# Four weight units per buffer, loaded by every fourth partition, in a hybrid layer on eight cores

## The chip, the cores and the metric

The kernel runs as one program on the 8 cores of one Trainium2 chip. Cores 0 to 3 are on one die, cores 4 to 7 on the other. The time is device microseconds of the slowest core. Every core reads all the weights from memory and computes its own 32 of the 256 tokens; no core waits for another.

## The reference

One transformer layer on 272 tokens (16 learned ones ahead of 256), width 2048, all in float32. Cut to its matrix products:

```python
xn = rmsnorm(h, g_pre_mix)
z = xn @ w_in + b_in                     # q, k, v, gates, o, aq, ak, av, ga, gb
hm = mlstm_chunkwise(mq, mk, mv, mi, log_sigmoid(mf))
ya = headnorm(hm) * mh_norm * sigmoid(mo)
yb = swa_sink_attention(aq, ak, av, sinks)
y = (sigmoid(ga) * (ya @ w_a) + sigmoid(gb) * (yb @ w_b)) @ w_out
h = h + rmsnorm(y, g_post_mix)
u = conv3(rmsnorm(h, g_pre_ffn) @ w_up) + conv_b
h = h + rmsnorm((gelu(u_gate) * u_val) @ w_down, g_post_ffn)
```

## The kernel before

**Units.** All weights are cut into 280 units of 1 MB (128 partitions of 8 KB: four tiles of 512 columns of one matrix). `order()` lists them in the order in which TensorE takes them: `q`, `aq`, `akv`, `k` and `mo` mixed (units 0 to 51), then `ga`, `gb`, `wb`, `v`, `wa`, `wo`, from unit 148 `up` and from 236 `dn`. TensorE goes through them in this order in one loop, `unit(u)` for most, `attention_weights(u)` and `key_weights(u)` for 12 of them. Before it touches a unit it waits for `full(u)`, the semaphore of that unit's transfer. Its eight matmuls (or fewer, or up to 64 small ones) take the unit from `raw` as the moving operand; line 1017 is that of most units, 1014 that of `dn`, 1053 that of `k`, and line 1079 folds a block of four units once it is complete. The work of attention, of the recurrent part and of the norms is hung in between units.

**The buffer.** `raw` is one tile of 12 slots (`RAW = 12`), 8 KB per partition each. Unit u lies in slot u mod 12. SyncE issues all the weight loads in order on its queue, and `free(u)` (lines 430 to 440) makes it wait until unit u - 12 has been consumed.

**Pairs.** Units 2 to 239 are loaded two at a time by `load_pair` (line 442): after `free` of both, two transfers of 1 MB (line 447), one to the even partitions and one to the odd ones, each writing 16 KB in a row to each of 64 partitions. Both count on one semaphore, so either unit of the pair is ready only when both transfers have landed. There are six such buffers.

**Singles.** The last 40 units (240 and up) go one by one with `load_single` (line 449), 8 KB to each of 128 partitions (line 454). Line 452 waits ahead of each until unit u - 5 (later u - 4 and u - 3) has landed, so at most five are on their way. The last two units are cut into four pieces.

Of the kernel before, what the change touches and what calls it, by code (L numbers as in the profile page):

```python
# [19 lines left out]
P = 128  # L20
# [46 lines left out]
UNIT = UK * BLK  # L67
# [28 lines left out]
N = len(UNITS)  # L96
# [10 lines left out]
PAIRS = 6  # L107
RAW = 2 * PAIRS

SINGLE_FROM = N - 40  # L110
assert SINGLE_FROM % RAW == 0

FLIGHT = {u: 5 if u < N - 24 else 4 if u < N - 12 else 3 for u in range(SINGLE_FROM, N)}
HEAD, TAIL = 3 * P, P

# [53 lines left out]
def block_units(w):  # L169

    return w.reshape(-1, UK, P, BLK).transpose(0, 2, 1, 3).reshape(-1, P, UNIT)


def weight_stream(w_in, w_a, w_b, w_out, w_up, w_down):
    def blocks(w):
        return [block_units(w[:, c:c + BLK]) for c in range(0, w.shape[1], BLK)]

    w_k = w_in[:, C_K:C_V].T.reshape(M_HEADS, M_QK, D)
    up = []
    for i in range(FT // 2):  # L180
        gate = slice(2 * P * i, 2 * P * (i + 1))
        value = slice(D_FF + 2 * P * i, D_FF + 2 * P * (i + 1))
        up.append(block_units(np.concatenate([w_up[:, gate], w_up[:, value]], axis=1)))
    parts = {"q": blocks(w_in[:, C_Q:C_K]), "aq": blocks(w_in[:, C_AQ:C_AK]), "akv": blocks(w_in[:, C_AK:C_GA]), "k": w_k[:, None],
             "mo": blocks(w_in[:, C_MO:C_AQ]), "ga": blocks(w_in[:, C_GA:C_GB]), "gb": blocks(w_in[:, C_GB:]),
             "v": blocks(w_in[:, C_V:C_GATE]), "wb": blocks(w_b), "wa": blocks(w_a), "wo": blocks(w_out), "up": up, "dn": blocks(w_down)}
    stream = np.stack([parts[name][b][i] for name, b, i, per in UNITS])
    end = stream[-2:].reshape(2, P, UK, BLK).transpose(1, 0, 2, 3).reshape(P, 2 * UK, BLK)
    end = np.concatenate([end[:, :, 0:HEAD].reshape(P, -1), end[:, :, HEAD:].reshape(P, -1)], axis=1)
    last = [np.ascontiguousarray(end[:, at:at + n]) for at, n in LAST_PIECES]  # L190
    singles = np.concatenate([stream[:2], stream[SINGLE_FROM:-2]])
    pairs = stream[2:SINGLE_FROM].reshape(SINGLE_FROM // 2 - 1, 2, P, UNIT)
    pairs = pairs.reshape(-1, 2, P // 2, 2, UNIT).transpose(0, 3, 2, 1, 4)
    return singles, np.ascontiguousarray(pairs), last


def core_masks(core):
# [25 lines left out]
def build_program():  # L223
    nc = bass.Bass("TRN2", target_bir_lowering=False)

    def given(name, *shape):
        return nc.dram_tensor(name, list(shape), F32, kind="ExternalInput").ap()

    w_pairs, w_singles = given("w_pairs", SINGLE_FROM // 2 - 1, 2, P // 2, 2, UNIT), given("w_singles", N - SINGLE_FROM, P, UNIT)
    w_last = [given(f"w_last{i}", P, n) for i, (at, n) in enumerate(LAST_PIECES)]  # L230
    params_d = given("params", P, N_PARAMS)
    w_gate_d, b_gate_d = given("w_gate", P, KT, 2 * M_HEADS), given("b_gate", GATE_ROWS, 1)
# [5 lines left out]
    with ExitStack() as ctx:  # L238
        base = [16512]

        def put(name, shape, dt=F32, at=None):
            size = 4
            for n in shape[1:]:
                size *= n
            size = (size + 31) // 32 * 32
            if at is None:
                at = base[0]
                base[0] += size
            assert at + size <= 229344, (name, at + size)
            return nc.alloc_sbuf_tensor_at(name, list(shape), dt, offset=at)  # L250

        def sem(name):
            return ctx.enter_context(nc.semaphore(name))

        def lay(at, **tensors):

            made = []
            for name, (shape, dt) in tensors.items():
                made.append(put(name, shape, dt, at))
                size = 4  # L260
                for n in shape[1:]:
                    size *= n
                at += (size + 31) // 32 * 32
            return made
# [3 lines left out]
        raw = put("raw", [P, RAW, UNIT])  # L268
# [10 lines left out]
        params = put("params", [P, N_PARAMS])  # L279
# [15 lines left out]
        w_gate, m_row, token_on = lay(sig_at, w_gate=([P, KT, GATE_COLS], F32), m_row=row, token_on=([M_HEADS, 2, T], F32))  # L295
        b_gate = put("b_gate", [GATE_ROWS, 1])
# [15 lines left out]
        b_av, att_mask, sink_rows = put("b_av", [1, A_KV * DH]), put("att_mask", [2 * NQ, NK]), put("sink_rows", [2 * NQ, 2 * ATT_STEPS])  # L312
# [43 lines left out]
            return v.unsqueeze(1).to_broadcast([v.shape[0], n, v.shape[1]])  # L356

        pair_full = [sem(f"pair_full{n}") for n in range(PAIRS)]
        single_full = [sem(f"single_full{n}") for n in range(RAW)]
        unit_done, evac_up, evac_down, fold_done, fold_used = (sem(n) for n in ("unit_done", "evac_up", "evac_down", "fold_done", "fold_used"))  # L360
        x_in = [sem(f"x_in{n}") for n in range(3)]
# [52 lines left out]
        def full(u):  # L414

            if u < 2:
                return single_full[u], 16
            if u >= SINGLE_FROM:
                turn, slot = divmod(u - SINGLE_FROM, RAW)
                return single_full[slot], 16 * (turn + 1 + (slot < 2))  # L420
            turn, slot = divmod(u // 2, PAIRS)
            return pair_full[slot], 32 * (turn if slot == 0 else turn + 1)

        def row_part(c, n):

            return x_tok[0:n, c, :] if c < 2 else x_last[0:n, :]

        @block.sync
        def _(sp):
            def free(u):  # L430

                before = u - RAW
                if before >= 0:
                    name, b, q_, per = UNITS[before]
                    if name == "akv":
                        sp.wait_ge(akv_done, q_ + 1)
                    elif name == "k":
                        sp.wait_ge(qw_done, 2 * b + 2)
                    else:
                        sp.wait_ge(unit_done, PLAIN_NO[before])  # L440

            def load_pair(pair):
                free(2 * pair)
                free(2 * pair + 1)
                slot = 2 * (pair % PAIRS)
                for parity in range(2):
                    sp.dma_start(raw[parity:P:2, slot:slot + 2, :], w_pairs[pair - 1, parity]).then_inc(pair_full[pair % PAIRS], 16)  # L447

            def load_single(u):
                free(u)  # L450
                if u in FLIGHT:
                    sp.wait_ge(*full(u - FLIGHT[u]))
                source = w_singles[u if u < 2 else u - SINGLE_FROM + 2]
                sp.dma_start(raw[:, u % RAW, :], source).then_inc(single_full[u % RAW], 16)

            def load_last(piece):
                at, n = LAST_PIECES[piece]
                sp.dma_start(end_raw[:, at:at + n], w_last[piece]).then_inc(last_full[piece], 16)

            for c, (s0, n) in enumerate(ROW_PARTS[:2]):  # L460
                sp.dma_start(row_part(c, n), x_token_d[s0:s0 + n, :]).then_inc(x_in[c], 16)
            load_single(0)
            load_single(1)
            for pair in range(1, PAIRS):
                load_pair(pair)
            for pair in range(PAIRS, SINGLE_FROM // 2):
                load_pair(pair)
            for u in range(SINGLE_FROM, N - 2):
                load_single(u)
            free(N - 2)  # L470
            free(N - 1)
            sp.wait_ge(*full(N - 5))
            load_last(0)
            sp.wait_ge(*full(N - 4))
            for piece in range(1, len(LAST_PIECES)):
                load_last(piece)
            sp.wait_ge(out_ready, 1)
            sp.dma_start(out_d[:, 0:BLK // 2], out_t[:, 0:BLK // 2]).then_inc(out_stored, 16)
            sp.wait_ge(out_stored, 32)
# [846 lines left out]
```

## Time and profile before

| | |
|---|---|
| median of 3 runs | 881.88 us (881.49 to 916.82) |
| span of the profiled execution, slowest core | 881.6 us |
| spans of the 8 cores | 879.4 to 881.6 us |
| TensorE busy | 733.6 us, 83% |
| busy share of the DMA engines | nine tenths or more in 38 of 40 slices |
| bytes moved by a core | 297.73 MB, mean 338 GB/s |
| weight transfers | 238 for the pairs, 40 single ones, 4 for the last two units |

The span runs from the first to the last instruction of a core. The page does not give that execution's own time; the span differs from the times of the two runs near it, 881.49 and 881.88, by 0.3 us at most. TensorE and the DMA engines are both busy most of the time, so the share alone does not say which of them sets the end; that is to be read stage by stage.

### The profile page before, as it was taken

To read this page: it belongs to the slowest core of one execution; us is meant where nothing else is said; L and a number is where in the kernel's file an instruction comes from. 1 tells how busy PE (TensorE), PEld (TensorE's weight loads), DVE (VectorE), ACT (ScalarE), POOL (GpSimd) and SP (SyncE) were. 2 spreads that over 40 slices of the span, in tenths; PEclk is the share of its full clock that TensorE was granted. 3 is DMA by queue.
4 is the path that set the end of the run, shared out by engine and by line. 5 is a ranking of instruction groups with operands and counts; after the bars stand their busy time and mean duration, and the time that the engine had idled before them with its cause. 6 is when DMAs were issued, how large, how long until landed. Compare 5 with 4: busy or idle time off the path is not lost.

```text
span 881.6 us, 11694 instructions; the slowest of 8 cores (879.4 to 881.6 us)
## 1 busy us (share of the span) xinstructions
PE 733.6 (83%) x4241; PEld 313.2 (36%) x4241; DVE 179.0 (20%) x494; ACT 92.8 (11%) x234; POOL 7.1 (1%) x28
## 2 busy tenths in 40 slices
PE   3999999999999988777776996887787877667897
PEld 2356555553333344322222342222132322010565
DVE  0340243233101110021112312222222222000001
ACT  4010023110111000020001110000000000000000
POOL 2000000000000000000000000000000000000000
PEclk9999999999999999989997999889989888565999
DMA  8999999999999999999999999999999999999996
GB/s 266 344 351 343 340 345 339 343 342 348 346 346 345 343 336 348 349 345 345 348 336 345 345 350 342 346 345 337 346 349 346 336 346 336 344 347 339 316 333 214
DMA packets 26587, 297.73 MB, mean 338 GB/s; under 512 B 4759, under 2 KB 5340, under 8 KB 5732
## 3 DMA queue, kind: packets, MB, share of 16 engines
q1 hardware_dynamic: 25808, 295.85, 97.5%
q10 hardware_dynamic: 724, 1.14, 0.5%
q8 instruction: 36, 0.59, 0.3%
q14 instruction: 19, 0.16, 0.1%
HBM read 296.70 MB, written 0.26 MB: 337 GB/s over the span
## 4 chain that ended last, share of the span: by engine, by line
DMA 55%; PE 40%; DVE 2%; issue 1%; SPq 1%; ACT 1%; DVEq 0%; ACTq 0%
DMA raw<-w_pairs 40%; PE ps_acc L1017 23%; DMA raw<-w_singles 12%; PE ps_fold L1079 3%; PE ps_x L1207 3%; PE ps_x L1180 2%; PE ps_x L1031 2%; DMA x_tok<-x_token 1%; PE ps_x L1028 1%; DMA raw<-w_last 1%; PE ps_x L1095 1%; PE ps_x L1053 1%; SPq L447 1%; PE ps_x L1272 0%; PE ps_x L1274 0%
## 5 line engine op out<-in xcount | busy, mean ns | idle before, releaser
L1017 PE MATMUL ps_acc<-raw,op_x 128*34 128x512 f32 x704 | 182.2, 657 | 52.2 <-DMA raw<-w_pairs 48.6
L1017 PE MATMUL ps_acc<-raw,xn 128*34 128x512 f32 x576 | 136.1, 605 | 5.1 <-DMA raw<-w_pairs 4.1
L767 DVE COPY folded_in<-ps_acc 34x512 f32<-34x512 f32 (+2 forms) x59 | 39.9, 676 | 359.4 <-PE ps_acc L1017 260.9
L1017 PEld LDWEIGHTS ps_acc<-raw,op_x 128*34 128x34 f32 x704 | 43.0, 119 | 160.8 <-issue 159.8
L1014 PE MATMUL ps_acc<-raw,g_op 128*32 128x512 f32 x264 | 52.6, 872 | 28.3 <-DMA raw<-w_singles 23.0
L565 ACT COPY folded_in<-ps_acc 34x512 f32<-34x512 f32 (+2 forms) x59 | 33.3, 565 | 381.4 <-PE ps_acc L1017 282.1
L1079 PEld LDWEIGHTS ps_fold<-fold_two,folded_in 128*128 128x128 f32 x416 | 55.2, 206 | 50.3 <-issue 50.1
L1017 PE MATMUL ps_acc<-raw,op_b 128*34 128x512 f32 x256 | 63.0, 631 | 10.9 <-DMA raw<-w_pairs 10.9
L1079 PE MATMUL ps_fold<-fold_two,folded_in 128*128 128x34 f32 x416 | 60.9, 294 | 1.3 <-DVE folded_in L767 1.3
L1017 PEld LDWEIGHTS ps_acc<-raw,xn 128*34 128x34 f32 x576 | 31.0, 113 | 75.5 <-issue 74.4
L1017 PE MATMUL ps_acc<-raw,op_a 128*34 128x512 f32 x128 | 30.9, 624 | 13.7 <-DMA raw<-w_pairs 7.2
L1011 PE MATMUL ps_acc<-raw,p_x 128*34 128x256 f32 x256 | 31.9, 396 | 9.4 <-DMA raw<-w_pairs 7.7
L1263 PEld LDWEIGHTS ps_x<-ident,ones 128*128 128x128 f32 x258 | 30.1, 191 | 10.0 <-issue 10.0
L1263 PE MATMUL ps_x<-ident,ones 128*128 128x128 f32 x258 | 33.6, 282 | 0.0
L1017 PEld LDWEIGHTS ps_acc<-raw,op_b 128*34 128x34 f32 x256 | 14.6, 115 | 45.7 <-issue 45.4
L1014 PEld LDWEIGHTS ps_acc<-raw,g_op 128*32 128x32 f32 x264 | 7.7, 129 | 64.7 <-issue 64.2
L730 DVE TENSOR_TENSOR u_t<-ps_fold,r_row 128x136 f32<-128x136 f32 x22 | 6.6, 300 | 103.3 <-PE ps_fold L1079 103.3
L1011 PEld LDWEIGHTS ps_acc<-raw,p_x 128*34 128x34 f32 x256 | 16.0, 115 | 22.4 <-issue 14.1
L651 ACT ACTIVATE ge<-c_t 128x64 f32<-128x64 f32 x22 | 5.6, 256 | 167.1 <-DVE c_t L743 167.1
L1017 PEld LDWEIGHTS ps_acc<-raw,op_a 128*34 128x34 f32 x128 | 7.6, 114 | 32.7 <-issue 32.6
L1207 PE MATMUL ps_x<-probs_rs,x_tok 128*128 128x272 f32 x64 | 18.9, 417 | 0.0
L1053 PE MATMUL ps_x<-q,raw 128*64 128x34 f32 x512 | 16.5, 224 | 1.3 <-DVE keys L830 1.3
(235 smaller groups left out, 457.1 us busy)
## 6 DMA issues: line engine op xcount, KB each, us to landing
raw<-w_pairs SPq DMA_DIRECT2D x238, 1024.0 KB, 26.5
raw<-w_singles SPq DMA_DIRECT2D x40, 1024.0 KB, 12.2
x_tok<-x_token SPq DMA_DIRECT2D x2, 1024.0 KB, 10.3
raw<-w_last SPq DMA_DIRECT2D x1, 1152.0 KB, 9.7
raw<-w_last SPq DMA_DIRECT2D x2, 384.0 KB, 7.6
x_last<-x_token ACTq DMA_DIRECT2D x1, 512.0 KB, 11.0
params<-params ACTq DMA_DIRECT2D x1, 265.0 KB, 13.7
w_gate_in<-w_gate ACTq DMA_DIRECT2D x1, 128.0 KB, 17.3
```

What stands on the lines that cost most here:

```text
L447: sp.dma_start(raw[parity:P:2, slot:slot + 2, :], w_pairs[pair - 1, parity]).then_inc(pair_full[pair % PAIRS], 16)
L565: nc.scalar.copy(folded_in[0:r, n % 2, 0:width], ps_acc[n % 2][0:r, 0:width]).then_inc(evac_up, 1)
L767: nc.vector.tensor_copy(folded_in[64:64 + r, n % 2, 0:width], ps_acc[n % 2][64:64 + r, 0:width]).then_inc(evac_down, 1)
L1011: last = nc.tensor.matmul(acc[64 * par:64 * par + NQ, 0:M_V], p_x[:, k, 2 * b + par, :], w_k[:, par * M_V:(par + 1) * M_V], start=(k == 0) ...
L1014: last = nc.tensor.matmul(acc[OWN * kk:OWN * (kk + 1), :], g_op[:, k, :], w_k, start=(q_ == 0), stop=(q_ == per - 1))
L1017: last = nc.tensor.matmul(acc[64 * half:64 * half + NQ, :], operand[name][:, k, :], w_k, start=(k < 2), stop=(k >= KT - 2))
L1031: last = nc.tensor.matmul(X[3][0:n, c * A_KV * DH:(c + 1) * A_KV * DH], xn[:, k, KEY0 + k0:KEY0 + k0 + n], w_k[:, 2 * P:2 * P + A_KV * DH] ...
L1053: last = nc.tensor.matmul(X[2 * half][r, j * NQ:(j + 1) * NQ], raw[:, u % RAW, k * P + 64 * part_:k * P + 64 * part_ + 64], q[:, head, :], ...
L1079: last = nc.tensor.matmul(ps_fold[n % 2][:, j * NQ:(j + 1) * NQ], folded_in[:, n % 2, j * P:(j + 1) * P], fold_two[:], start=True, stop=True)
L1180: last = nc.tensor.matmul(X[2 * (c % 2)][0:n, 0:HQ], xn[:, k, s0:s0 + n], q_w[:, k, :, :].rearrange("p h t -> p (h t)"), start=(k == 0), s ...
L1207: last = nc.tensor.matmul(X[2 * (k % 2)][:, 0:HQ], row_part(c, n)[:, k * P:(k + 1) * P], probs_rs[0:n, c, :], start=(c == 0), stop=(c == 2))
L1263: nc.tensor.matmul(ss_rows[:, P:2 * P], ones[:], ident[:], start=True, stop=True)
```

## The change

Units 24 to 239 are loaded four at a time. Three buffers of four slots take the place of six of two, in the same 12 slots. A load of four waits until the four units that lay in the slots are consumed and then issues four transfers of 1 MB: the first to partitions 0, 4, 8 and so on, the second to 1, 5, 9 and so on. Each writes 32 KB in a row to each of 32 partitions. All four count on one semaphore, so that each of the four units is ready only when all four transfers have landed. In memory the weights of these units are laid so that each transfer reads 1 MB in a row. Units 0 to 23 and the last 40 are loaded as before. The number of 1 MB transfers stays the same, and the computation is not touched.

```diff
+QUAD_FROM, QUADS, PARTS = 24, RAW // 4, 4
+assert QUAD_FROM % RAW == 0
@@ weight_stream
-    pairs = stream[2:SINGLE_FROM].reshape(SINGLE_FROM // 2 - 1, 2, P, UNIT)
-    pairs = pairs.reshape(-1, 2, P // 2, 2, UNIT).transpose(0, 3, 2, 1, 4)
-    return singles, np.ascontiguousarray(pairs), last
+    pairs = stream[2:QUAD_FROM].reshape(-1, 2, P // 2, 2, UNIT).transpose(0, 3, 2, 1, 4)
+    quads = stream[QUAD_FROM:SINGLE_FROM].reshape(-1, 4, P // PARTS, PARTS, UNIT).transpose(0, 3, 2, 1, 4)
+    return singles, np.ascontiguousarray(pairs), np.ascontiguousarray(quads), last
@@ build_program
+        quad_full = [sem(f"quad_full{n}") for n in range(QUADS)]
@@ full(u)
+            if u >= QUAD_FROM:
+                turn, slot = divmod((u - QUAD_FROM) // 4, QUADS)
+                return quad_full[slot], 16 * PARTS * (turn + 1)
@@ sync
+            def load_quad(quad):
+                first = QUAD_FROM + 4 * quad
+                for u in range(first, first + 4):
+                    free(u)
+                slot = first % RAW
+                for part_ in range(PARTS):
+                    sp.dma_start(raw[part_:P:PARTS, slot:slot + 4, :], w_quads[quad, part_]).then_inc(quad_full[quad % QUADS], 16)
...
-            for pair in range(PAIRS, SINGLE_FROM // 2):
+            for pair in range(PAIRS, QUAD_FROM // 2):
                 load_pair(pair)
+            for quad in range((SINGLE_FROM - QUAD_FROM) // 4):
+                load_quad(quad)
             for u in range(SINGLE_FROM, N - 2):
                 load_single(u)
```

## Rows read from the trace of the kernel before

**Rows 1.** The page: span, engines' busy time, the DMA rate in 40 slices.
```profile
span 881.6 us, 11694 instructions; the slowest of 8 cores (879.4 to 881.6 us)
PE 733.6 (83%) x4241; PEld 313.2 (36%) x4241; DVE 179.0 (20%) x494; ACT 92.8 (11%) x234; POOL 7.1 (1%) x28
GB/s 266 344 351 343 340 345 339 343 342 348 346 346 345 343 336 348 349 345 345 348 336 345 345 350 342 346 345 337 346 349 346 336 346 336 344 347 339 316 333 214
```

**Rows 2.** The page: the chain that ended last.
```profile
DMA 55%; PE 40%; DVE 2%; issue 1%; SPq 1%; ACT 1%; DVEq 0%; ACTq 0%
```

**Rows 3.** Stretches: span of each, engines busy, PEclk, DMA share, GB/s.
```profile
60.00:160.00 100.00, 97.75 (x954) 57.43 (x952) 31.98 (x97) 16.85 (x56) 0.00 (x0) 1.00 1.00 342
160.00:250.00 90.00, 88.79 (x461) 39.52 (x460) 21.40 (x54) 11.82 (x40) 0.00 (x0) 1.00 1.00 346
340.00:600.00 260.00, 203.54 (x998) 75.92 (x998) 52.27 (x148) 24.38 (x48) 0.89 (x3) 0.92 1.00 345
600.00:740.00 140.00, 110.03 (x459) 36.80 (x456) 32.56 (x103) 9.19 (x22) 0.00 (x0) 0.88 1.00 344
740.00:755.00 15.00, 10.91 (x56) 3.64 (x56) 4.21 (x14) 2.58 (x5) 0.00 (x0) 0.76 0.97 335
755.00:800.00 45.00, 27.14 (x126) 4.03 (x122) 1.37 (x2) 1.26 (x3) 0.00 (x0) 0.61 0.99 342
```

**Rows 4.** One line's issues: core 5, units 30 and 31 (issue time, landing).
```profile
L447 SPq DMA_DIRECT2D raw<-w_pairs x2: 472/527/582, 93.8 to 94.3; - x2
...
DMA to landing us min/median/max: 17.1/18.7/20.2
```

**Rows 5.** The same, core 5, units 34 and 35.
```profile
L447 SPq DMA_DIRECT2D raw<-w_pairs x2: 472/532/592, 109.0 to 109.5; - x2
```

**Rows 6.** The same, core 1, units 30 and 31, then 34 and 35.
```profile
L447 SPq DMA_DIRECT2D raw<-w_pairs x2: 472/527/582, 97.3 to 97.8; - x2
...
DMA to landing us min/median/max: 12.7/14.0/15.4
...
L447 SPq DMA_DIRECT2D raw<-w_pairs x2: 472/530/587, 112.6 to 113.1; - x2
```

**Rows 7.** The same, core 5, units 46 and 47, and TensorE's timeline at unit 44.
```profile
L447 SPq DMA_DIRECT2D raw<-w_pairs x2: 471/526/582, 136.7 to 137.2; - x2
...
DMA to landing us min/median/max: 23.6/24.9/26.3
...
158.16 1.91 PE L1017 MATMUL ps_acc<-raw,xn 128*34 128x512 f32 x8 [0.99 <-DMA raw<-w_pairs]
```

**Rows 8.** The same, core 5, units 62 and 63, then 66 and 67.
```profile
L447 SPq DMA_DIRECT2D raw<-w_pairs x2: 472/527/582, 188.0 to 188.5; - x2
...
DMA to landing us min/median/max: 20.9/22.2/23.6
...
L447 SPq DMA_DIRECT2D raw<-w_pairs x2: 471/537/603, 203.4 to 203.9; - x2
```

**Rows 9.** DMA issues on the page: KB each, us to landing.
```profile
out<-out_t SPq DMA_DIRECT2D x1, 128.0 KB, 1.7
```

**Rows 10.** TensorE's timeline: eight matmuls of `up`, at two clocks.
```profile
598.55 1.91 PE L1017 MATMUL ps_acc<-raw,op_x 128*34 128x512 f32 x8 [1.92 <-DMA raw<-w_pairs]
611.10 3.61 PE L1017 MATMUL ps_acc<-raw,op_x 128*34 128x512 f32 x8 [2.90 <-DMA raw<-w_pairs]
```

**Rows 11.** The chain in order of time, around the first singles: start, us, what.
```profile
721.50 30.82 DMA raw<-w_pairs
752.32 0.02 issue
...
752.39 0.33 SPq L454
```

**Rows 12.** One line's issues: core 5, the singles 240 and 241.
```profile
L454 SPq DMA_DIRECT2D raw<-w_singles x1: 336/336/336, 740.1 to 740.1; - x1
...
DMA to landing us min/median/max: 15.1/15.1/15.1
...
L454 SPq DMA_DIRECT2D raw<-w_singles x1: 328/328/328, 746.1 to 746.1; - x1
```

**Rows 13.** SyncE's waits: us in total, times, longest.
```profile
SPq L440 <- PE ps_acc L1017: 492.6, 201, 25.8
```

**Rows 14.** TensorE's timeline: matmuls of `dn`.
```profile
758.30 1.06 PE L1014 MATMUL ps_acc<-raw,g_op 128*32 128x512 f32 x8 [0.39 <-DMA raw<-w_singles]
761.86 1.94 PE L1014 MATMUL ps_acc<-raw,g_op 128*32 128x512 f32 x8 [2.50 <-DMA raw<-w_singles]
```

More of the change, by code:

```diff
@@ L227, in given @@
         return nc.dram_tensor(name, list(shape), F32, kind="ExternalInput").ap()
-    w_pairs, w_singles = given("w_pairs", SINGLE_FROM // 2 - 1, 2, P // 2, 2, UNIT), given("w_singles", N - SINGLE_FROM, P, UNIT)
+    w_quads = given("w_quads", (SINGLE_FROM - QUAD_FROM) // 4, PARTS, P // PARTS, 4, UNIT)
+    w_pairs, w_singles = given("w_pairs", QUAD_FROM // 2 - 1, 2, P // 2, 2, UNIT), given("w_singles", N - SINGLE_FROM, P, UNIT)
     w_last = [given(f"w_last{i}", P, n) for i, (at, n) in enumerate(LAST_PIECES)]
@@ L1289 @@
     conv_w, conv_b = np.asarray(conv_w)[0], np.asarray(conv_b)[0]
-    singles, pairs, last = weight_stream(w_in, np.asarray(w_a)[0], np.asarray(w_b)[0], np.asarray(w_out)[0], np.asarray(w_up)[0],
+    singles, pairs, quads, last = weight_stream(w_in, np.asarray(w_a)[0], np.asarray(w_b)[0], np.asarray(w_out)[0], np.asarray(w_up)[0],
                            np.asarray(w_down)[0])
@@ L1315 @@
         maps.append({
-            **{f"w_last{i}": piece for i, piece in enumerate(last)}, "w_pairs": pairs, "w_singles": singles, "params": params, "w_gate": w_gate, "b_gate": b_gate, "b_av": b_av, "sink_rows": sink_rows,
+            **{f"w_last{i}": piece for i, piece in enumerate(last)}, "w_pairs": pairs, "w_quads": quads, "w_singles": singles, "params": params, "w_gate": w_gate, "b_gate": b_gate, "b_av": b_av, "sink_rows": sink_rows,
             "x_token": np.ascontiguousarray(every), "token_on": on, "att_mask": att,
```

## The prediction

> **What bounds the kernel now.** I read the page first. TensorE is busy 83% of 881.6 us, and from the second slice to the 39th a core moves 316 to 351 GB/s without a hole [rows 1]. So the DMA engines never rest. The chain of waits is the second view: 55% DMA and 40% TensorE [rows 2]. The TensorE part is misleading. A weight transfer is issued when a slot comes free, so a chain that passes through a slot's release goes on along TensorE even where the queue had twenty microseconds of work ahead of it. The stretches settle it: from 60 to 740 us the DMA share is 1.00 and the rate 342 to 346 GB/s, whether TensorE is busy 97.75 of 100 us or 110 of 140 [rows 3]. The transfers bound the kernel, from the second slice to the last, and TensorE matters only through the times at which it gives slots back.
>
> What protects that state is the depth of the queue. SyncE waits 492.6 us in all for slots [rows 13], and behind each wait lie many transfers already issued. I use one measure, the **margin**: the landing of the last transfer already in the queue less the time of the next issue. A transfer issued with an empty queue needs some time before its bytes flow. The shortest issue to landing in the profile is 1.7 us, for 128 KB [rows 9]; I take it as that time, though it holds a little data too. A stall of the DMA engines is then 1.7 us less the margin, and nothing where the margin is above 1.7.
>
> **What is neither added nor removed.** The 216 units from 24 to 239 are 226.5 MB in 216 transfers of 1 MB, before and after. At 345 GB/s [rows 3] they take 656.5 us. SyncE issues two transfers in a row now and four then, 0.53 us each [rows 5]: the second to fourth come 0.5 to 1.6 us after the first, behind a transfer that alone lasts 3.0 us (1.05 MB at 345 GB/s), so this costs nothing. Nothing but SyncE's own loads stands behind its waits.
>
> **Term 1, the rate.** A run per partition grows from 16 to 32 KB. The trace holds the step before this one: the singles of 8 KB on 128 partitions move 342 GB/s from 755 to 800 us, the pairs of 16 KB on 64 partitions 345 [rows 3], 0.9% apart. But the pairs themselves vary from 342 (60 to 160 us) to 346, so the step is not larger than the spread of one form. I take 0 for the next step. The bounds are the same step once more, up or down: 0.9% of 656.5 is 5.8 us either way.
>
> Every fourth partition instead of every second could matter for the writing side. The Trainium skill (SBUF — State Buffer, section "Door 1: The DMA port swizzle") states that DMA bandwidth depends on how many of 16 ports the partitions reach, with four neighbours on one port, and that 32 partitions in a row reach only 8. By that rule a step of four still reaches all 16, so the rate would stay; 32 in a row, half the ports, would be another matter. That the pairs lose nothing against the singles agrees with it; no row here shows 32 partitions.
>
> **Term 2, coarser release, where TensorE is late.** Quad u to u+3 is issued when unit u-9 is done. That is when the pair of u+2 and u+3 is issued today, and ahead of it stands the queue up to unit u-1. So each margin is read off two issues of today.
> - Quad 32, core 5: the pair of 34 and 35 is issued at 109.0 [rows 5]; unit 31 lands at 94.3 + 20.2 = 114.5 [rows 4]. Margin 5.5, no stall. On core 1 the issue is at 112.6 and unit 31 lands at 97.8 + 15.4 = 113.2 [rows 6]. Margin 0.6, a stall of 1.1 us. Core 1 has the shortest span of all (879.4), 2.2 us below the slowest [rows 1], so this hides in its lead: 0 to 1.1.
> - Quad 64: here TensorE starts later than before, since unit 44 must wait for the whole quad. Unit 47 lands at 137.2 + 26.3 = 163.5 us, and TensorE began unit 44 at 158.16 [rows 7]. It is late by 5.4 us from there on, as it is busy 88.79 of the 90 us from 160 [rows 3] and can't catch up. The issue moves from 203.4 to 208.8, and unit 63 lands at 188.5 + 23.6 = 212.1 [rows 8]: margin 3.3, no stall. If one pass of eight matmuls or two ran at half clock after a longer wait, 3.61 instead of 1.91 us each [rows 10], the margin would shrink by 1.7 to 3.4, to 1.6 or -0.1: a stall of 0.1 to 1.8. A stall here delays the queue too, so it is not paid again at quads 68 and 72. I take 0.5.
> - From 340 to 740 us TensorE needs 110 of 140 us [rows 3], 9.6 of each 12.2 us that a quad of 4.19 MB lasts. When it gives a quad back, two others, 24.3 us of transfers, are less 9.6 done: margin about 15. Nothing.
>
> The waits of TensorE get longer and rarer, 2.6 us a quad instead of half that twice, and the granted clock (0.92 and 0.88 in these stretches) may fall a little. That is hidden under the 15 us.
>
> **Term 3, the hand-over to the singles.** Line 452 lets unit 241 out when unit 236 has landed. Today it is issued at 746.1 [rows 12], half way through; then the whole quad 236 to 239 must be there, at 752.3 [rows 11]. Only unit 240 is in the queue then, issued at 740.1 and landing at 755.2 [rows 12]: margin 2.9, above 1.7. Today's hand-over already shows a dip, 335 GB/s and a share of 0.97 over 15 us [rows 3], so I take 0.5, between 0 and 1.7. TensorE begins the quad 6 us later than today, but a single lands each 3.07 us (1.05 MB at 342 GB/s) and takes it 1.06 to 1.94 [rows 14], so it catches up within five or six units, long before the end.
>
> **Sum.** 881.6 of span, with 0.3 around it, is 881.9, also the median. Plus 0.5 (quads 32 and 64), plus 0.5 (hand-over), plus 0 for the rate: 882.9, say 883.
>
> **The rivals.**
> - *The longer runs carry more.* If 16 to 32 KB gives what 8 to 16 KB seems to give, 0.9%, the time is 883 - 5.8 = 877. For it: the pairs are above the singles. Against it: the pairs' own spread. The Trainium skill (DMA: Bandwidth & Descriptors, "Rules for kernel authors") asks for transfers of at least 1 MB over 128 partitions and merging of small ones; the size stays 1 MB here, so this rule alone promises nothing.
> - *The rate leaves its plateau upward.* It would need 353 GB/s over the whole stretch for 2% (656.5 - 17.6 = 638.9 us); the best slice is 351 [rows 1]. The time would be 864 or less. The Trainium skill (HBM Reference, "Specifications (TRN2)") gives a core's share of the memory as about 358 GB/s, by which the estimate would be 632.7 us for the stretch, and 859 in all; the trace stays 4% below it throughout.
> - *Three coarse buffers run dry.* TensorE late by two half-clock passes at quads 64 and again later, core 1's stall not hidden, and the hand-over at its full price: 1.1 + 1.8 + 1.7, and once more 1.8, is 6.4: 888. For it: margins of 0.6 and 3.3 us. Against it: the other cores' slack and that one stall widens the next margin.
> - *Slower: the writes to every fourth partition flow worse.* One mechanism, over all 54 quads. The nearest bad row is the 335 GB/s at the hand-over: 226.5 MB take 676 us, 19.6 more, a time of 903. It decides from 336 GB/s down (656.5 + 17.6 us). Against it: going from 128 to 64 partitions cost nothing.
> - *The long runs are cut again* into pieces of 16 KB or less, so that the change does less than it says: then only terms 2 and 3 are left, and the time is my forecast's.
>
> **How the numbers follow.** My forecast (with the last rival, which gives the same time) has 0.65, and its own range is 880 to 886. The longer runs at 877: 0.15. Dry buffers at 888: 0.12. Worse flow at 903: 0.06. The plateau left upward: 0.02. The range reaches to the second and third and their bounds, 876 to 890. About 2% is what a measurement can tell from no change: faster by that 0.02, within it 0.92, slower 0.06.
>
> **What would show it.** In the changed kernel's profile the stretch from 340 to 740 us should keep 343 to 347 GB/s at a share of 1.00, and the last quad should land at 752 to 754. TensorE's waits for the quads should be about half as many as for the pairs, each twice as long. The margin at quads 32 and 64 should be 1 to 6 us, with no slice from 60 to 250 us below 336. The median issue to landing of the quads should stay near 26 us. I am wrong if that stretch is at 336 or less, or above 349, or if the DMA share falls below 1.00 between 100 and 250 us.

## The result, and the profile after

The changed kernel takes 1.0032 times as long as the kernel before (95% interval 1.0017 to 1.0047), 2.8 us more on 882.6: no change at the bound of 2%, but a small loss clear of noise. (The medians over all 22 executions of each kernel, 889.12 and 882.6 us, hold some in which a die was disturbed, 10 of the changed kernel's; the ratios, and the means over executions below, leave them out.)

The page of the profile after, with the lines that answer to [rows 1, 2, 9]: span, engines, the DMA engines in 40 slices, queues, the chain, the loads.

```profile
span 882.1 us, 11694 instructions; the slowest of 8 cores (874.8 to 882.1 us)
...
PE 741.5 (84%) x4241; PEld 319.6 (36%) x4241; DVE 179.0 (20%) x494; ACT 93.0 (11%) x234; POOL 7.1 (1%) x28
...
GB/s 288 345 350 326 351 300 336 350 337 329 343 339 344 347 349 351 345 346 351 343 353 345 337 348 347 351 346 349 347 345 348 353 346 333 306 340 347 345 330 218
DMA packets 19675, 297.73 MB, mean 338 GB/s; under 512 B 4759, under 2 KB 5340, under 8 KB 5732
...
DMA 47%; PE 46%; SPq 3%; issue 2%; DVE 2%; ACT 1%; DVEq 0%; ACTq 0%
...
raw<-w_quads SPq DMA_DIRECT2D x216, 1024.0 KB, 18.7
```

The profiled execution took 883.84 us beside its span of 882.1. The rate, which ran between 316 and 351 GB/s before, now has four low slices where it had none: 326 in the fourth, 300 in the sixth (110 to 132 us), 329 in the tenth and 306 in the 35th (750 to 772 us). Between the tenth and the 35th it is mostly higher. The packets fell from 26,587 to 19,675, by 6,912: that is 32 for each of the 216 transfers, as many as there are fewer runs. So the long runs did arrive as long packets, and the rival that they are cut again is out.

The same stretches as in [rows 3], on the slowest core (3): span, busy time of the engines, granted clock, DMA share, GB/s.

```profile
60.00:160.00 100.00, 95.96 (x871) 56.88 (x870) 27.95 (x84) 15.19 (x51) 0.00 (x0) 0.98 0.97 331
160.00:250.00 90.00, 87.60 (x526) 40.74 (x523) 24.81 (x66) 12.57 (x41) 0.00 (x0) 1.00 0.98 338
...
340.00:600.00 260.00, 210.75 (x1038) 80.76 (x1040) 52.01 (x147) 24.26 (x48) 0.89 (x3) 0.89 1.00 347
600.00:740.00 140.00, 109.66 (x462) 35.79 (x458) 33.01 (x103) 10.06 (x24) 0.00 (x0) 0.89 1.00 348
740.00:755.00 15.00, 10.93 (x58) 4.67 (x60) 3.53 (x12) 0.84 (x2) 0.00 (x0) 0.86 0.81 289
755.00:800.00 45.00, 28.33 (x142) 4.50 (x134) 2.92 (x8) 3.01 (x6) 0.00 (x0) 0.65 1.00 336
```

Two things happened at once. Where the queue is deep, 340 to 740 us, the rate is 347 and 348 instead of 345 and 344. Where it is thin, the DMA engines stand still: 3% of 100 us, 2% of 90 and 19% of 15, together 7.7 us of this core.

The margins can be read as before. The issues of the quads on core 3, in pairs of the quad in front and the quad that waits: units 28 to 31 and 32 to 35 (the first two of its transfers), then 60 to 63 and 64 to 67; last, the singles 240 and 241.

```profile
L463 SPq DMA_DIRECT2D raw<-w_quads x4: 469/576/579, 96.4 to 98.1; - x4
...
DMA to landing us min/median/max: 7.0/11.1/14.7
...
L463 SPq DMA_DIRECT2D raw<-w_quads x2: 469/657/845, 111.6 to 112.1; - x2
...
L463 SPq DMA_DIRECT2D raw<-w_quads x4: 469/578/657, 195.2 to 197.0; - x4
...
DMA to landing us min/median/max: 9.3/13.2/15.9
...
L463 SPq DMA_DIRECT2D raw<-w_quads x4: 469/576/1855, 210.6 to 212.3; - x4
...
L470 SPq DMA_DIRECT2D raw<-w_singles x1: 336/336/336, 737.9 to 737.9; - x1
...
DMA to landing us min/median/max: 14.5/14.5/14.5
...
L470 SPq DMA_DIRECT2D raw<-w_singles x1: 328/328/328, 750.0 to 750.0; - x1
...
DMA to landing us min/median/max: 6.4/6.4/6.4
```

Quad 32: the queue in front lands at 98.1 + 14.7 = 112.8, the issue is at 111.6, margin 1.2. Quad 64: 197.0 + 15.9 = 212.9 less 210.6, margin 2.3. Single 241: unit 240 lands at 737.9 + 14.5 = 752.4, the issue is at 750.0, margin 2.4. So the margins are about those foreseen, and the stalls are not. Unit 241 itself lands at 756.4, 4.0 us behind unit 240, while on core 2, with the same margin (750.1 less 747.7), it is 3.1 us behind, about as long as a transfer lasts. The same two singles on core 2:

```profile
L470 SPq DMA_DIRECT2D raw<-w_singles x1: 336/336/336, 735.9 to 735.9; - x1
...
DMA to landing us min/median/max: 14.2/14.2/14.2
...
L470 SPq DMA_DIRECT2D raw<-w_singles x1: 327/327/327, 747.7 to 747.7; - x1
...
DMA to landing us min/median/max: 5.5/5.5/5.5
```

Read in this way on all eight cores, the margin is below 4 us at one or more of the quads 64, 68 and 72 on every core (1.5 to 3.8), at two or three of them in a row on six, and at quad 32 on three (0.6 to 1.2). From 340 to 740 us its median is about 14 us on every core, and it is never below 7.8. In the kernel before, the shortest from 60 to 340 us is 5.6.

In this execution a pause of one core went with a gain of its neighbour. The stretch from 60 to 160 us on core 0, and on core 1:

```profile
60.00:160.00 100.00, 95.23 (x866) 57.66 (x867) 27.95 (x84) 15.17 (x51) 0.00 (x0) 0.97 0.97 331
...
60.00:160.00 100.00, 95.96 (x938) 57.13 (x936) 30.42 (x92) 16.49 (x54) 0.00 (x0) 0.98 1.00 349
```

Before, each core moved 341 to 343 GB/s in this stretch. Cores 2 and 3, and 6 and 7, show the same: 349 beside 331, 350 beside 330, so that each of these three pairs moves 680 instead of 682 to 686. The result is uneven spans: 874.8 to 882.1 us instead of 879.4 to 881.6. In these two executions the mean of the eight spans fell by 2.0 us, but more executions don't bear that out. Over the 12 of the changed kernel the mean span is 880.1 us and the slowest core's 884.0, with 6.2 to 13.9 us between the shortest and the longest span. For the kernel before, more spans are on record only beside the experiments; in the group where it took as long as here (21 executions, median 882.45 us) the mean is 878.9, the slowest 880.6, with 3.5 us between. By these, the mean core loses about 1 us, and the rest of the loss is that the cores drift apart.

### The profile page after: what moved, and what is told of

It is laid out like the page before. It is cut to its first block, busy times and chain, and to the rows that moved or that the text cites. A ratio compares the mean times of both kernels' runs of the same rounds, so it can differ in the third digit from the quotient of the medians.

```text
span 882.1 us, 11694 instructions; the slowest of 8 cores (874.8 to 882.1 us)
## 1 busy us (share of the span) xinstructions
PE 741.5 (84%) x4241; PEld 319.6 (36%) x4241; DVE 179.0 (20%) x494; ACT 93.0 (11%) x234; POOL 7.1 (1%) x28
## 2 busy tenths in 40 slices
DMA packets 19675, 297.73 MB, mean 338 GB/s; under 512 B 4759, under 2 KB 5340, under 8 KB 5732
## 4 chain that ended last, share of the span: by engine, by line
DMA 47%; PE 46%; SPq 3%; issue 2%; DVE 2%; ACT 1%; DVEq 0%; ACTq 0%
DMA raw<-w_quads 33%; PE ps_acc L1035 27%; DMA raw<-w_singles 13%; PE ps_fold L1097 3%; PE ps_x L1225 3%; SPq L463 2%; PE ps_x L1198 2%; PE ps_x L1049 2%; PE ps_x L1046 2%; DMA x_tok<-x_token 1%; PE ps_x L1071 1%; PE ps_acc L1029 1%; PE ps_x L1113 1%; PE ps_x L1239 0%; PE ps_fold L1113 0%
## 5 line engine op out<-in xcount | busy, mean ns | idle before, releaser
L1035 PE MATMUL ps_acc<-raw,op_x 128*34 128x512 f32 x704 | 178.3, 650 | 50.8 <-DMA raw<-w_quads 46.8
L1097 PEld LDWEIGHTS ps_fold<-fold_two,folded_in 128*128 128x128 f32 x416 | 57.5, 214 | 51.3 <-issue 51.1
L1032 PE MATMUL ps_acc<-raw,g_op 128*32 128x512 f32 x264 | 49.7, 838 | 27.6 <-DMA raw<-w_singles 21.4
L1097 PE MATMUL ps_fold<-fold_two,folded_in 128*128 128x34 f32 x416 | 63.3, 301 | 1.5 <-DVE folded_in L785 1.5
L1035 PE MATMUL ps_acc<-raw,op_a 128*34 128x512 f32 x128 | 33.8, 681 | 9.8 <-DVE op_a L949 6.5
L1029 PE MATMUL ps_acc<-raw,p_x 128*34 128x256 f32 x256 | 34.5, 425 | 5.6 <-DMA raw<-w_quads 5.6
L1071 PEld LDWEIGHTS ps_x<-q,raw 128*64 128x64 f32 x512 | 17.2, 145 | 6.5 <-issue 6.4
## 6 DMA issues: line engine op xcount, KB each, us to landing
raw<-w_quads SPq DMA_DIRECT2D x216, 1024.0 KB, 18.7
```

What stands on the lines that cost most here:

```text
L1029: last = nc.tensor.matmul(acc[64 * par:64 * par + NQ, 0:M_V], p_x[:, k, 2 * b + par, :], w_k[:, par * M_V:(par + 1) * M_V], start=(k == 0) ...
L1032: last = nc.tensor.matmul(acc[OWN * kk:OWN * (kk + 1), :], g_op[:, k, :], w_k, start=(q_ == 0), stop=(q_ == per - 1))
L1035: last = nc.tensor.matmul(acc[64 * half:64 * half + NQ, :], operand[name][:, k, :], w_k, start=(k < 2), stop=(k >= KT - 2))
L1071: last = nc.tensor.matmul(X[2 * half][r, j * NQ:(j + 1) * NQ], raw[:, u % RAW, k * P + 64 * part_:k * P + 64 * part_ + 64], q[:, head, :], ...
L1097: last = nc.tensor.matmul(ps_fold[n % 2][:, j * NQ:(j + 1) * NQ], folded_in[:, n % 2, j * P:(j + 1) * P], fold_two[:], start=True, stop=True)
```

## The experiments

All ratios are to the kernel before, run on the same chip. Two theories stood against each other. **A:** the 32 KB runs raise the rate, and the coarse release thins the queue in two places; the two nearly cancel. **B:** neither does anything that lasts: the higher rate comes from a shorter queue, and a pause of one core is made up by the others.

### 1. The length of a run, with the coarse release kept

`run16`: four units issued and waited for together, by the transfers of before. (In the cuts of this section and the next, `...` at the end of a line stands for its `.then_inc`; in each run the weights are laid in memory so that a transfer still reads in a row.)

```diff
-    sp.dma_start(raw[part_:P:PARTS, slot:slot + 4, :], w_quads[quad, part_]) ...
+    half, parity = divmod(part_, 2)
+    sp.dma_start(raw[parity:P:2, slot + 2 * half:slot + 2 * half + 2, :], w_quads[2 * quad + half, parity]) ...
```

> One part of the change alone: from unit 24 on four units are issued and waited for together in three buffers, as in the changed kernel, but by the transfers of before (two per pair, 16 KB runs on every second partition). Theory A (two opposing parts: the 32 KB runs raise the rate, the coarse release thins the queue): from 340 to 740 us the cores fall back from 346-348 to 343-345 GB/s, the thin places stay (60-160 us at 330 on some cores, 740-755 us at 290-320), and the time is 3 to 5 us above the changed kernel, 887 to 890. Theory B (the rate rose because fewer transfers are queued, 18.7 us to landing instead of 26.5): 340-740 us stays at 346-348 and the time is that of the changed kernel within 1.5 us.

`run8`: the same with four transfers of one unit each.

```diff
-    sp.dma_start(raw[part_:P:PARTS, slot:slot + 4, :], w_quads[quad, part_]) ...
+    sp.dma_start(raw[:, slot + part_, :], w_quads[4 * quad + part_]) ...
```

> The coarse release of the changed kernel (four units issued and waited for together from unit 24), but by four transfers of 8 KB runs to all 128 partitions. With the run of 16 KB (run16: 344-345 GB/s, ratio 1.0069) and the changed kernel (32 KB: 346-348, 1.0032) it makes a series of one variable. Theory A (each run on a partition has a small fixed cost, so the gain halves at each doubling): 8 KB loses twice what 16 KB loses against 32, so 340-740 us at 340-342 GB/s and a ratio of 1.013 to 1.017. Theory B (only the step from 16 to 32 KB, or every fourth partition, brought something): 340-740 us at 344-345 and a ratio of 1.005 to 1.009, as run16.

Measured: run16 1.0069 (1.0049 to 1.0089), run8 1.0128 (1.0111 to 1.0144). The stretches 340 to 600 and 600 to 740 us on core 2, in run8, in run16 and in the changed kernel:

```profile
340.00:600.00 260.00, 205.33 (x1030) 78.05 (x1026) 50.84 (x142) 24.56 (x49) 0.89 (x3) 0.90 1.00 342
600.00:740.00 140.00, 109.05 (x456) 36.65 (x456) 31.71 (x99) 9.18 (x22) 0.00 (x0) 0.88 1.00 341
```

```profile
340.00:600.00 260.00, 208.23 (x1032) 77.73 (x1028) 51.80 (x146) 24.13 (x48) 0.89 (x3) 0.90 1.00 344
600.00:740.00 140.00, 106.39 (x451) 34.74 (x450) 32.64 (x101) 9.76 (x23) 0.00 (x0) 0.89 1.00 345
```

```profile
340.00:600.00 260.00, 211.51 (x1030) 80.31 (x1028) 52.08 (x148) 24.45 (x49) 0.89 (x3) 0.88 1.00 348
600.00:740.00 140.00, 106.44 (x466) 34.62 (x462) 32.63 (x101) 9.76 (x23) 0.00 (x0) 0.91 1.00 348
```

With the release held fixed, 8, 16 and 32 KB give 341, 344 and 348 GB/s on this core at a share of 1.00 (342, 344 and 347 as means of the eight cores from 340 to 740 us), and each doubling takes 0.59% and then 0.37% off the time (5.2 and 3.3 us, either uncertain by some 2.2 us, by the two intervals). The size of the step varies between executions: the eight-core mean is 344 to 345 in the four profiles with 16 KB runs there (the kernel before, run16, before_thin and its repeat), and 345 to 347 in the eight with 32 KB runs for most or all of it. The changed kernel's own profile is at the top of these, and over all of them the step is nearer to 1.5 GB/s than to 3. In run16 and in the changed kernel a load takes as long to land, 18.9 and 18.7 us, so the length of the queue, theory B, is not what raised the rate. run8 came out just below what was expected of A, 1.0128 against 1.013 to 1.017. And run16 is 6.1 us slower than the kernel before by the release alone (interval 4.3 to 7.9), with the same rate from 340 to 740 us, 344: that is the price which the long runs had to pay off, and it is not paid in the deep stretch.

### 2. Which partitions

`quad_one`: one 4 MB transfer to all 128 partitions per four units. `block32`: four transfers, each to 32 neighbouring partitions.

```diff
-QUAD_FROM, QUADS, PARTS = 24, RAW // 4, 4
+QUAD_FROM, QUADS, PARTS = 24, RAW // 4, 1
```

> The changed kernel with one transfer of 4 MB to all 128 partitions for each four units, in place of four of 1 MB to every fourth partition; the runs stay 32 KB, the release stays coarse. Theory L (the run's length sets the rate, the step between partitions nothing): 340-740 us at 346-348 GB/s as in the changed kernel, and its time within 0.3%. Theory S (the transfers to every fourth partition brought the gain, or protect against neighbours blocking each other): 340-740 us at 340-344 GB/s or less, and a time 4 us or more above the changed kernel's.

```diff
-    sp.dma_start(raw[part_:P:PARTS, slot:slot + 4, :], w_quads[quad, part_]) ...
+    sp.dma_start(raw[part_ * (P // PARTS):(part_ + 1) * (P // PARTS), slot:slot + 4, :], w_quads[quad, part_]) ...
```

> The changed kernel, but each of the four transfers goes to 32 neighbouring partitions instead of every fourth; runs stay 32 KB. Theory P (what counts is that the partitions of a transfer are spread): the rate of each transfer falls well below, to between half and nine tenths of 347 GB/s, and the time is 950 us or more. Theory Q (the transfers queued behind one another even this out, only the run's length counts): 340-740 us at 345-348 GB/s and the changed kernel's time within 0.3%.

Measured: quad_one 1.0043 (1.003 to 1.0056), so within the noise of the changed kernel; block32 1.4724 (1.4679 to 1.477). (quad_one's profiled execution took 897.31 us, the longest of its six, with the longest spans on cores 5 to 7; core 2, shown here, had a span of 876.4.) The same two stretches on core 2, quad_one first:

```profile
340.00:600.00 260.00, 208.94 (x1020) 77.42 (x1014) 52.66 (x148) 24.71 (x49) 0.89 (x3) 0.90 1.00 348
600.00:740.00 140.00, 107.22 (x472) 35.66 (x474) 33.64 (x106) 9.24 (x23) 0.00 (x0) 0.91 1.00 346
```

```profile
340.00:600.00 260.00, 163.41 (x739) 66.63 (x740) 22.00 (x48) 14.97 (x30) 0.00 (x0) 0.77 1.00 212
600.00:740.00 140.00, 81.87 (x304) 26.22 (x298) 16.64 (x45) 7.70 (x15) 0.89 (x3) 0.72 1.00 212
```

The step between partitions brings nothing of itself: with 32 KB runs, one transfer to all partitions and four to every fourth move 346 to 348 on this core (346.5 and 347 as means of the eight from 340 to 740 us). Neighbouring partitions move 212 with the DMA engines busy all the time. A load there takes 38.6 us to land (median), so by an estimate eight of them stand in the queue (38.6 us at 212 GB/s are 8.2 MB), and even so nothing evens out. The Trainium skill (SBUF — State Buffer, section "Door 1: The DMA port swizzle") counts 8 of 16 ports for 32 partitions in a row, with an asymptote of about 218 GB/s; by that rule the trace agrees, at 212.

### 3. The hand-over to the singles

`before_thin`: the kernel before, with the changed kernel's hand-over and nothing else of it.

```diff
     if u in FLIGHT:
         sp.wait_ge(*full(u - FLIGHT[u]))
+    if u == SINGLE_FROM + 1:
+        sp.wait_ge(*full(SINGLE_FROM - 1))
```

> The kernel before, with one wait added: unit 241 is issued only when the pair 238, 239 has landed, so that it has unit 240 alone ahead of it, as in the changed kernel's hand-over. No other part of the change. Theory A: 740-755 us falls from 335-341 GB/s to 290-320 with a share near 0.85, and the time rises by 1.5 to 2.5 us (ratio 1.002 to 1.003). Theory B (the hand-over is free, its price in the changed kernel was chance): within 0.5 us.

> before_thin once more, since its interval was wide (1.0071, 0.9996 to 1.0147): the kernel before with unit 241 held back until the pair 238, 239 has landed. Theory A: ratio 1.002 to 1.004, 740-755 us at 210 to 320 GB/s. Theory B: 0.9995 to 1.0005.

The first try was inconclusive, 1.0071 (0.9996 to 1.0147). The second gave 1.004 (1.0028 to 1.0053): 3.5 us for one wait, in the kernel before. Its slowest core, 0, from 740 to 755 us, and the issue of unit 241:

```profile
740.00:755.00 15.00, 10.77 (x64) 3.91 (x64) 4.84 (x16) 1.07 (x3) 0.00 (x0) 0.98 0.64 225
...
L456 SPq DMA_DIRECT2D raw<-w_singles x1: 328/328/328, 754.2 to 754.2; - x1
...
DMA to landing us min/median/max: 7.0/7.0/7.0
```

The hole is deeper than the one that it was to stand for. From 740 to 755 us the eight cores move 191 to 290 GB/s here, 246 in the mean, and 286 to 330 in the changed kernel, 305 in the mean; from 735 to 775 us the means are 299 and 327, beside 337 before. The margin at unit 241 is the same in both, 2.3 to 2.4 us on every core, and why the holes differ is open. So 3.5 us is what such a wait can cost, and not a measurement of the changed kernel's own hand-over.

`quads_hand`: the changed kernel with this wait taken off three singles.

```diff
-    if u in FLIGHT:
+    if u in FLIGHT and u not in (SINGLE_FROM + 1, SINGLE_FROM + 2, SINGLE_FROM + 3):
         sp.wait_ge(*full(u - FLIGHT[u]))
```

> The changed kernel, but units 241 to 243 don't wait for the landing of the last quad and go out as soon as their slots are free; from 244 on the limit is as before. Theory A: the stretch 740-755 us rises from 286-330 to 335 GB/s or more and the time falls by 1 to 2.5 us, to about 883. Theory B (that a core's pause there is made up by others and later): the stretch rises, the time stays within 0.7 us.

Measured: 1.0009 (0.9983 to 1.0035), and 315 to 338 GB/s in that stretch instead of 286 to 330, where A had 335 or more. The ratio is 2 us below the changed kernel's, as A has it; the intervals overlap, so this run alone would not settle it.

### 4. Quads only where the queue is deep

`quads_late` starts the quads at unit 96, where TensorE has caught up; `quads_late_hand` adds the edit of `quads_hand`.

```diff
-QUAD_FROM, QUADS, PARTS = 24, RAW // 4, 4
+QUAD_FROM, QUADS, PARTS = 96, RAW // 4, 4
```

> Four units together only from unit 96 on, where TensorE is no longer behind; pairs before. The hand-over to the singles as in the changed kernel. Theory A (thin margins at quads 24 to 36 and 64 to 72 cost, long runs gain): 60-250 us back at 341-346 GB/s with a share of 1.00, 340-740 us at 346-348; time 880 to 882, below the kernel before by 1 to 2 us. Theory B (pauses of one core are given to its neighbour and cost nothing): time equal to the changed kernel within 0.7 us.

> Both repairs: four units together from unit 96 on, and units 241 to 243 without the wait for the last quad. Theory A: all stretches at 341 GB/s or more, 340-740 us at 346-348; 144 units at 0.8% more rate are 3.5 us; time 878 to 880, 2 to 4 us (0.3 to 0.45%) below the kernel before. Theory B: the changed kernel's time within 0.7 us.

Measured: quads_late 1.0023 (1.0003 to 1.0044), a miss: the stretches from 60 to 250 us came back to 340 to 346 GB/s at a share of 1.00 on every core, but the hand-over stayed (218 GB/s on core 1), and from 340 to 740 us the rate was 342 to 347 and not the 346 to 348 expected. quads_late_hand 1.0 (0.9982 to 1.0017), above the 878 to 880 us expected: letting three singles out early does not seem as good as the finer hand-over of before. The three singles are worth 2.0 us here as well (1.0023 less 1.0000), within the noise again.

`quads_mid` has pairs up to unit 95, quads from 96 to 227 and pairs again for the 12 units before the singles. `mid_one` is the same with one 4 MB transfer per quad.

```diff
+QUAD_TO = SINGLE_FROM - RAW
...
             for quad in range((QUAD_TO - QUAD_FROM) // 4):
                 load_quad(quad)
+            for pair in range(QUAD_TO // 2, SINGLE_FROM // 2):
+                load_pair(pair)
```

> Four units together only from 96 to 227, pairs before and after, so that both thin stretches (TensorE late up to 300 us, the hand-over at 750 us) are as in the kernel before. Theory A (long runs gain 0.5 to 0.9% on what they carry): 132 units, 403 us, are 2 to 3.6 us shorter; time 0.2 to 0.4% below the kernel before (ratio 0.996 to 0.998). Theory B (the coarse release costs something in the deep stretch too, which eats the gain): ratio 0.999 to 1.001.

> quads_mid once more, to narrow its interval (0.9975, 0.9925 to 1.0025; its eight lower times were 879.9 to 880.9 beside 881.4 to 883.2 of the kernel before). Theory A: ratio 0.997 to 0.9985. Theory B (nothing gained): 0.999 to 1.001.

> Four units together from 96 to 227 only, as in quads_mid, but each four by one 4 MB transfer to all 128 partitions. Theory L: equal to quads_mid within 0.1%, ratio 0.997 to 0.999. Theory S: slower than quads_mid by 2 us or more.

Measured: quads_mid 0.9975 (0.9925 to 1.0025), too wide; again 0.9982 (0.9973 to 0.9991); mid_one 0.9981 (0.9972 to 0.999). Both beat both kernels, by 1.6 us against the one before (interval 0.8 to 2.4) and about 4.4 against the changed one. So the losses lie in the two thin places, and with these left out the long runs gain. The cores of quads_mid_again:

```profile
core 0: 876.8 us, clock 0.908
core 1: 874.4 us, clock 0.912
core 2: 876.4 us, clock 0.909
core 3: 878.7 us, clock 0.911
core 4: 876.0 us, clock 0.906
core 5: 876.8 us, clock 0.913
core 6: 876.5 us, clock 0.904
core 7: 875.5 us, clock 0.910
```

## Why the prediction was right, and where its steps were not

The forecast of 883 us, within 2% of before, held: 1.0032 times 882.6 is 885.4, in the range of 876 to 890 and in the forecast's own range of 880 to 886. But it was the sum of three small terms, and each was mis-sized: the losses measured 6.1 us against 1.0, the gain 3.3 against 0. That the sum came within 2.4 us of the time is in part luck, as the two errors have opposite signs.

- **What bounds the kernel.** Right: every difference measured here came by way of the transfers. TensorE's busy time hardly moved, 731 to 748 us on the eight cores before and 733 to 743 after; the page's 733.6 and 741.5 are of two different cores.
- **Term 1, the rate, taken as 0.** Wrong. It is 3.3 us of gain (uncertain by some 2.2), measured by run16 against the changed kernel. The rival of the longer runs had the mechanism, at 5.8 us. The failed step is "the step is not larger than the spread of one form": the singles' row stood for 8 KB at a place with few transfers on their way, and the spread of the pairs over stretches hid a step that shows cleanly once one variable is changed at a place with a share of 1.00.
- **Terms 2 and 3 together, taken as 1.0.** Wrong by six times: 6.1 us, by run16, where both are kept and nothing else of the change. How it divides is not settled.
- **Term 2, coarser release, taken as 0.5.** The margins were near those foreseen: 0.6 to 5.5 at quads 32 and 64, 1.2 and 2.3 on the core above. The price was not. In quads_late the stretches of quads 24 to 72 were whole again, and it is 0.8 us below the changed kernel though it gives up the long runs of 72 units, a third of 3.3 us: 1.9 us by this estimate. What run16 lost less the 3.5 of before_thin_again leaves 2.6. Both are differences within the noise. One step that failed is "it is not paid again at quads 68 and 72": on cores 0, 1, 2 and 4 the first transfer of one of these two quads again landed 4.4 us or more behind its forerunner, where a transfer of 1 MB lasts 3.0. Another is that the reading on cores 5 and 1 stood for all: quad 32 was thin on cores 0, 3 and 7.
- **Term 3, the hand-over, taken as 0.5.** Wrong by four to seven times: 2.0 us by quads_hand and by quads_late_hand, which take only part of the wait away, 3.5 by before_thin_again, whose hole is deeper, and 3.6 by quads_late against quads_mid_again. Margin foreseen 2.9, found 2.4.
- **The step under both,** "a stall is 1.7 us less the margin", failed. The 1.7 us were those of a store of 128 KB, an eighth of a load and in the other direction. Unit 241 on core 3, issued 2.4 us before the queue was landed, itself landed 6.4 us after its issue, so 4.0 us behind its forerunner instead of 3.07. In before_thin_again, with the same margin, it is 7.0 and 4.6 on core 0. But a margin alone does not give the delay either: on core 2 of the changed kernel, again at 2.4, unit 241 landed 3.1 us behind, in time. And the delay of the landing is too small a measure: on core 3, 19% of 15 us, 2.9 us of the DMA engines' time, went where the landing was late by 0.9, and on core 2, where it was in time, the share was still 0.86. The margin looks at the last of 16 engines, and the share is their mean; that the others were dry earlier is the likely reading, but no view here shows single engines.
- **"It hides in core 1's lead."** Wrong in kind: the slowest core, which sets the time, was core 1, 2, 3, 4, 5 or 6 in one or another of the 12 executions, and so no core has a lead to hide in.

The sum of what was measured: 6.1 - 3.3 = 2.8 us, against 1.0 foreseen. Both parts are run16's ratio against the two kernels, so the sum closes by construction; an independent look is quads_mid_again: 132 long-run units without either price gained 1.6 us, which for 216 units is 2.6, near the 3.3.

**The marks.** From 340 to 740 us 343 to 347 GB/s was foreseen, 346 to 349 came on the eight cores. The last quad landed at 750.0 on core 3 (745.3 to 751.5 on the eight), not at 752 to 754, which fits the higher rate. The margin in this stretch, "about 15", was 14. The time to landing was to stay near 26 us and was 18.7: I had not carried over that a load issued later stands behind a shorter queue, though my own margin of 15 said it. Slices of 326, 300 and 329 GB/s and shares of 0.97 and 0.98 lie between 60 and 250 us, where none below 336 and no share below 1.00 was to be; that was named as a sign of being wrong, and it is the sign of terms 2 and 3. TensorE's waits for the loads of line 1035 (1017 before) were to be half as many and twice as long. The waits after:

```profile
PE ps_acc L1035 <- DMA raw<-w_quads: 64.3, 25, 4.3
```

Before there were 38 on core 5, 70.7 us in all, the longest 3.6, and 32 on this core, 3, 59.3 us in all: a fifth to a third fewer, and each longer by nearly two fifths.

**The other rivals.** Dry buffers (888) named the right mechanism at too high a price, as the higher rate was not set against it. Worse flow through every fourth partition (903) is out by quad_one, though block32 shows what the neighbouring choice would have cost. The plateau was not left by 2%: 348 is 0.9% above 345. (The prediction's "4% below it throughout" was loose: the best slice, 351, is 2% below 358.)

## What to carry to other kernels

On a kernel whose transfers never rest, as this one, a coarser load buys rate with queue depth. Price the two apart, by one run that coarsens only the release, and use the coarse form only where the queue stays deep. Here the DMA engines kept a share of 1.00 with margins of 5.6 us and more (the kernel before, 60 to 340 us) and stood still for a part of the stretches where they were 0.6 to 3.8; what lies between was not tried by itself. Units 96 to 227 alone gained 0.18%, and all 216 lost 0.32%. Look at the seams between two forms of load first: one wait at one seam, put into the kernel before, cost 3.5 us, about as much as the long runs gained everywhere.

## What the runs showed of the hardware

- With other things equal, runs of 8, 16 and 32 KB per partition moved 342, 344 and 347 GB/s as the mean of eight cores at once, from 340 to 740 us; over all profiles 16 KB gave 344 to 345 and 32 KB 345 to 347. One 4 MB transfer over 128 partitions moved as much as four of 1 MB over every fourth, 346.5 and 347.
- Four 1 MB transfers to 32 neighbouring partitions each moved 212 GB/s, 0.61 of 348, with some eight transfers in the queue by the estimate above.
- A 1 MB load with 2.4 us of work ahead of it landed 5.5 to 7.0 us after its issue on the three cores read here, and the DMA engines' mean share over those 15 us fell to 0.86, 0.81 and 0.64, far below what the delay of the one landing tells.
- While core 0 ran at 331 GB/s with pauses, core 1 ran at 349, and so in two more pairs of neighbours: 680 GB/s for each pair, against 682 to 686 before. The spans of the cores drifted apart, by 6.2 to 13.9 us in the changed kernel against some 3.5 before, and the slowest is the time.
